# RWKV phase: the coarse levels of the inverse as 32x32 tile products, and head 1's key blocks kept in the other half

## The diff under test

- The second coarse level computes only the 32x32 tiles that it needs: the products go from one quarter of 32 rows to another (`TO_SECOND`, `TO_FIRST`), 16 matmuls of 32 columns for a product in place of 16 of 64 columns. Y is evicted and Xt is replaced over 32 columns instead of 64.
- The first coarse level uses the four 32x32 diagonal tiles of each block (`WITHIN`), 32 matmuls of 32 columns for a product in place of 16 of 64 columns. For unit 0 it stays as it was (`ALL`).
- Head 1's key Gram block is written to the other 64 partitions. Its turned keys (`AH`) and products of the inverse (`GU`) follow it. So `key_products` and `inverse_products` use all four combinations of input rows and output rows in turn, instead of two.
- The turned keys of two blocks are made at once by 8 products with a 64x64 identity, with blocks 0 and 2, in place of one 128x128 transpose for each block. Block 2 now waits for the eviction of block 1, not of block 0.
- `key_products` moves ahead of `lora_products`, with the chain's fifth state product between them, and `lora_products` waits for ScalarE's `key_rows`; `key_rows` is two copies of 256 columns instead of one of 512, and stands ahead of `factor_out`.
- The Gram products of a last window's blocks 2 and 3 are two matmuls of 64 columns instead of one of 128.

```diff
-        AH = p.sb("AH", [P, 3, 2, NBK, P])
+        AH = p.sb("AH", [P, 3, 4, NBK, C])
...
+        QB = C // 2
+        quarter = lambda cc, i: slice(cc * C + i * QB, cc * C + (i + 1) * QB)
+        side = [slice(0, QB), slice(QB, C)]
+        ALL = [(HALF[cc], slice(0, C), HALF[cc], slice(0, C)) for cc in range(2)]
+        WITHIN = [(quarter(cc, i), side[i], quarter(cc, i), side[i]) for cc in range(2) for i in range(2)]
+        TO_SECOND = [(quarter(cc, 0), side[1], quarter(cc, 1), side[0]) for cc in range(2)]
+        TO_FIRST = [(quarter(cc, 1), side[0], quarter(cc, 0), side[1]) for cc in range(2)]
...
@@ lora_products
-                        pe.wait_ge(*gr_m.now(cur[0], 4))
+                        pe.wait_ge(*tm_cp.now(cur[0], 5))
@@ turn
-                    for k, src in enumerate((AR[:, u, b], Bn[:, u, b * P:(b + 1) * P], Kt[:, u, b * P:(b + 1) * P], vT[:, u, b * P:(b + 1) * P])):
-                        last = tr(Tb[b % 2][:, k * P:(k + 1) * P], src, ident[:])
+                    for i in range(2) if b % 2 == 0 else ():
+                        for cc in range(2):
+                            for e in range(2):
+                                mm(at64(Tb[e][HALF[cc ^ e]], i), AR[HALF[e], u, b + i, HALF[cc]], ident[HALF[e], HALF[e]], start=True, stop=True)
+                    for k, src in enumerate((Bn, Kt, vT)):
+                        last = tr(Tb[b % 2][:, (k + 1) * P:(k + 2) * P], src[:, u, b * P:(b + 1) * P], ident[:])
@@ grams
-                                    a = 2 if final(c) and b >= BB else 1
...
-                                    last = mm(bank[e][HALF[cc], k0:k0 + a * C].rearrange("p (a t) -> p a t", a=a),
-                                              src[HALF[e], u, t0:t0 + C], AR[HALF[e], u, b:b + 2 * a - 1:2, HALF[cc]], start=True, stop=True)
+                                    if final(c) and b >= BB:
+                                        mm(bank[e][HALF[cc], k0 + C:k0 + 2 * C], src[HALF[e], u, t0:t0 + C], AR[HALF[e], u, b + 2, HALF[cc]], start=True, stop=True)
+                                    to = HALF[cc ^ e] if k == 0 else HALF[cc]
+                                    last = mm(bank[e][to, k0:k0 + C], src[HALF[e], u, t0:t0 + C], AR[HALF[e], u, b, HALF[cc]], start=True, stop=True)
@@ diagonal becomes blocks
+                def blocks(bank, lhs, rhs, tiles):
                     for b in range(NBK):
-                        for cc in range(2):
-                            last = mm(bank[HALF[cc], b * step:(b + 1) * step], lhs(b)[HALF[cc]], rhs(b)[HALF[cc]], start=True, stop=True)
+                        for rows, m, to, cols in tiles:
+                            last = mm(bank[to, b * C + cols.start:b * C + cols.stop], lhs(b)[rows, m], rhs(b)[rows, cols], start=True, stop=True)
@@ key_products
-                    for e in range(2):
-                        last = diagonal(Tb[0][:, e * HB:(e + 1) * HB], lambda b: GM[:, n % 3, e, b, 1], lambda b: TM[:, n % 3, e, b, 2])
+                    for b in range(NBK):
+                        for cc in range(2):
+                            for e in range(2):
+                                last = mm(at64(Tb[cc][HALF[cc ^ e]], b), GM[HALF[cc], n % 3, e, b, 1], TM[HALF[cc], n % 3, e, b, 2], start=True, stop=True)
@@ right_products
-                        diagonal(Y0[:, h * HB:(h + 1) * HB], lambda b: GM[:, n % 3, h, b, 0], lambda b: X[:, u, h, b]).then_inc(inv_pe[h].sem, 1)
+                        blocks(Y0[:, h * HB:(h + 1) * HB], lambda b: GM[:, n % 3, h, b, 0], lambda b: X[:, u, h, b],
+                               TO_SECOND if level > FINE else WITHIN if n else ALL).then_inc(inv_pe[h].sem, 1)
@@ left_products
-                        diagonal(of(G[0], h), lambda b: Xt[:, u, h, b], lambda b: Y[:, h, b]).then_inc(inv_pe[h].sem, 1)
+                        blocks(of(G[0], h), lambda b: Xt[:, u, h, b], lambda b: Y[:, h, b], WITHIN if n else ALL).then_inc(inv_pe[h].sem, 1)
...
-                        diagonal(of(G[1] if level < LEVELS - 1 else Y0, h), lambda b: Y[:, h, b], lambda b: Xt[:, u, h, b]).then_inc(inv_pe[h].sem, 1)
+                        blocks(of(G[1] if level < LEVELS - 1 else Y0, h), lambda b: Y[:, h, b], lambda b: Xt[:, u, h, b],
+                               TO_FIRST if level > FINE else WITHIN if n else ALL).then_inc(inv_pe[h].sem, 1)
@@ inverse_products (the wait for both heads now stands ahead of all of it)
-                        diagonal(G[h], lambda b: Xt[:, u, h, b], lambda b: AH[:, n % 3, h, b], step=P).then_inc(inv_pe[h].sem, 1)
+                    for b in range(NBK):
+                        for cc in range(2):
+                            for e in range(2):
+                                row = cc ^ e
+                                last = mm(G[row][HALF[cc], b * P:(b + 1) * P], Xt[HALF[row], u, e, b], AH[HALF[row], n % 3, e:3 + cc:2 + cc - e, b], start=True, stop=True)
...
@@ turned_block
-                    if b >= 2:
-                        pe.wait_ge(*tm_cp.now(n, b - 1))
+                    if b == 2:
+                        pe.wait_ge(*tm_cp.now(n, 2))
@@ step of TensorE
                     chunk(4)
+                    if cur:
+                        key_products(*cur)
+                    chunk(5)
                     if nxt:
                         lora_products(out, cur, *nxt)
-                    chunk(5)
-                    if cur:
-                        key_products(*cur)
                     chunk(6)
@@ ScalarE: half_inverse, key_rows
-                    f(Y[:].rearrange("p h b c -> p (h b c)"), Y0[:], ACT.Copy).then_inc(inv_a.sem, 1)
+                    cols = slice(0, C if level == FINE else QB)
+                    f(Y[:, :, :, cols], Y0[:].rearrange("p (h b c) -> p h b c", h=2, b=NBK)[:, :, :, cols], ACT.Copy).then_inc(inv_a.sem, 1)
...
-                    f(AH[:, n % 3, :, :, HD:P], Tb[0][:].rearrange("p (e b d) -> p e b d", e=2, b=NBK), ACT.Copy).then_inc(tm_cp.sem, 1)
+                    for cc in range(2):
+                        last = f(AH[:, n % 3, 2 + cc], wide(Tb[cc][:, 0:HB]), ACT.Copy)
+                    last.then_inc(tm_cp.sem, 1)
@@ VectorE: right_in
-                        cp(Xt[:, u, h], m_(level, 1), wide((G[1], Y0)[level - FINE][:, h * HB:(h + 1) * HB])).then_inc(inv_v[h].sem, 1)
+                        cols = slice(0 if level == FINE else QB, C)
+                        cp(Xt[:, u, h][:, :, cols], m_(level, 1)[:, :, cols],
+                           wide((G[1], Y0)[level - FINE][:, h * HB:(h + 1) * HB])[:, :, cols]).then_inc(inv_v[h].sem, 1)
```

More of the change, by code:

```diff
@@ L2820, in chain @@
                     last.then_inc(st_pe.sem, 1)
-                def diagonal(bank, lhs, rhs, step=C):
+                def blocks(bank, lhs, rhs, tiles):
                     for b in range(NBK):
-                        for cc in range(2):
-                            last = mm(bank[HALF[cc], b * step:(b + 1) * step], lhs(b)[HALF[cc]], rhs(b)[HALF[cc]], start=True, stop=True)
+                        for rows, m, to, cols in tiles:
+                            last = mm(bank[to, b * C + cols.start:b * C + cols.stop], lhs(b)[rows, m], rhs(b)[rows, cols], start=True, stop=True)
                     return last
@@ L2872, in inverse_products @@
                         pe.wait_ge(*inv_v[h].now(n))
-                        apart(pe, idle_pe)
-                        diagonal(G[h], lambda b: Xt[:, u, h, b], lambda b: AH[:, n % 3, h, b], step=P).then_inc(inv_pe[h].sem, 1)
+                    apart(pe, idle_pe)
+                    for b in range(NBK):
[3 more added lines that the diff above has]
+                                last = mm(G[row][HALF[cc], b * P:(b + 1) * P], Xt[HALF[row], u, e, b], AH[HALF[row], n % 3, e:3 + cc:2 + cc - e, b], start=True, stop=True)
+                                if (b, cc) == (NBK - 1, 1):
+                                    last.then_inc(inv_pe[e].sem, 1)
                 def crossed(bank, lhs, rhs, starts=lambda b: False, b0=0, b1=NBK):
@@ L2879, in crossed @@
                             for e in range(2):
-                                last = mm(at64(bank[cc][HALF[e]], b), lhs(b, e)[HALF[cc]], rhs(b, e)[HALF[cc]],
+                                last = mm(at64(bank[cc][HALF[e]], b), lhs(b, e, cc)[HALF[cc]], rhs(b, e, cc)[HALF[cc]],
                                           start=starts(b), stop=False, skip_group_check=True)
@@ L2891, in value_products @@
                         apart(pe, idle_pe)
-                    crossed(SO, lambda b, e: TM[:, n % 3, e, b, 1], lambda b, e: TM[:, n % 3, e, b, 2], lambda b: b == 0, b0=b0, b1=b1)
+                    crossed(SO, lambda b, e, cc: TM[:, n % 3, e, b, 1], lambda b, e, cc: TM[:, n % 3, e, b, 2], lambda b: b == 0, b0=b0, b1=b1)
                     if final(c) and b1 == NBK:
-                        crossed(out_, lambda b, e: TM[:, n % 3, e, b, 2], lambda b, e: GR[:, e, b - BB, 1], b0=BB)
```

(16 more changed lines are left out.)

## What the kernel has to compute

```python
def step(S, inp):                       # one token; S is [value, key] for each of 8 heads of 64
    r_t, w_t, k_t, v_t, kk_t, b_t = inp # b = kk * a
    sa = jnp.einsum('bhij,bhj->bhi', S, kk_t)
    S = (S * w_t[:, :, None, :] - sa[..., None] * b_t[:, :, None, :]
         + v_t[..., None] * k_t[:, :, None, :])
    return S, jnp.einsum('bhij,bhj->bhi', S, r_t)
```

## Where the time went without the edit

| | |
|---|---|
| time, median of 3 executions | 1550.42 us (1545.91 to 1550.50) |
| profiled execution, slowest core (core 5) | span 1574.1 us |
| spans of the 8 cores in it | 1528.0 to 1574.1 us |
| PE busy | 1344.8 us (85%), 12742 matmuls |
| PE weight loads | 976.2 us (62%) |
| DVE, ACT, POOL busy | 775.4, 552.7, 455.2 us |
| RWKV phase in it | about 1060 to 1540 us |

### Profiler output for the unedited kernel

One profiled execution on the slowest core, in us unless ns is written; L12 is line 12 of the kernel. 1 busy time (PEld: TensorE's weight loads), 2 busy tenths in 40 slices (PEclk: granted clock), 3 DMA queues, 4 the chain that ended last, 5 costly groups with the idle time before them and its releaser, 6 DMA issues. The chain is left out here.

```text
span 1574.1 us, 31352 instructions; the slowest of 8 cores (1528.0 to 1574.1 us)
## 1 busy us (share of the span) xinstructions
PE 1344.8 (85%) x12742; PEld 976.2 (62%) x12742; DVE 775.4 (49%) x1497; ACT 552.7 (35%) x1094; POOL 455.2 (29%) x754
## 2 busy tenths in 40 slices
PE   4899999889889996997499749588999999898868
PEld 3545445789557675764266525466777778777754
DVE  3555562422564352876266435335656667664231
ACT  4444324011110011674245315144545455544110
POOL 2100002676654652120000040005353535443100
PEclk9999888779999998999699959599999999999979
DMA  8111110454222246443625051145344433433330
GB/s 222 47 27 31 31 45 9 122 157 146 80 89 88 87 123 189 115 137 94 145 52 123 12 174 56 40 132 132 63 101 119 95 73 87 106 76 81 98 113 28
DMA packets 226984, 147.44 MB, mean 94 GB/s; under 512 B 135685, under 2 KB 210282, under 8 KB 225431
## 3 DMA queue, kind: packets, MB, share of 16 engines
q1 hardware_dynamic: 223176, 136.44, 32.5%
q0 software_dynamic: 3296, 7.58, 1.6%
q10 hardware_dynamic: 370, 1.42, 0.3%
HBM read 108.70 MB, written 36.70 MB: 92 GB/s over the span
## 5 line engine op out<-in xcount | busy, mean ns | idle before, releaser
L414 PE MATMUL z_acc<-hT,z_wg 128*128 128x424 f32 (+1 forms) x464 | 184.7, 561 | 5.4 <-DVE z_xa L651 5.4
L414 PEld LDWEIGHTS z_acc<-hT,z_wg 128*128 128x128 f32 x464 | 94.5, 206 | 90.2 <-issue 90.2
L2712 PE MATMUL r_M<-h_own,mw 128*128 128x264 f32 x384 | 110.5, 432 | 5.6 <-issue 2.8
L606 PE MATMUL z_acc<-pw_wz,z_wg 128*128 128x176 f32 (+2 forms) x352 | 83.0, 389 | 8.3 <-POOL z_wg L703 7.3
L2712 PEld LDWEIGHTS r_M<-h_own,mw 128*128 128x128 f32 x384 | 75.3, 209 | 22.6 <-issue 5.0
L606 PE MATMUL z_acc<-hT,z_wg 128*128 128x176 f32 (+2 forms) x352 | 82.1, 389 | 2.8 <-DVE z_st L1172 2.8
L2649 POOL TENSOR_TENSOR r_fine_xt<-r_fine_xt,r_fine_p 64x14 f32<-64x14 f32 (+6 forms) x224 | 78.8, 352 | 17.6
L606 PE MATMUL z_acc<-hT,pw_wukv 128*128 128x176 f32 (+2 forms) x352 | 82.8, 391 | 0.0
L1647 PE MATMUL a_S<-a_kh,a_qh 97*128 97x512 f32 (+1 forms) x128 | 69.3, 629 | 14.9 <-DMA a_kh<-kT 14.9
L2647 POOL TENSOR_TENSOR r_fine_p<-r_fine_xt,r_fine_g 64x14 f32<-64x14 f32 (+6 forms) x224 | 76.3, 341 | 17.5
L2644 POOL TENSOR_TENSOR r_fine_xt<-r_fine_g,r_fine_id 64x256 f32<-64x256 f32 x16 | 12.9, 806 | 225.0 <-DMA r_fine_g<-fine_g_d 225.0
(11 more groups left out here) (609 smaller groups left out, 3018.2 us busy)
## 6 DMA issues: line engine op xcount, KB each, us to landing
z_wg<-in_w_in SPq DMA_DIRECT2D x22, 1024.0 KB, 6.5
mw<-in_w_in SPq DMA_DIRECT2D x12, 1024.0 KB, 6.8
ra<-zT SPq DMA_DIRECT2D x32, 256.5 KB, 4.0
kT<-p_qkT SPq DMA_DIRECT2D x16, 384.0 KB, 3.6
a_kh<-kT SPq DMA_DIRECT2D x7, 768.0 KB, 6.4
z_wg<-in_w_in SPq DMA_DIRECT2D x9, 512.0 KB, 5.3
v_d<-p_vb SPq DMA_DIRECT2D x16, 256.0 KB, 3.4
a_vh<-v_d SPq DMA_DIRECT2D x8, 512.0 KB, 9.6
```

Source lines behind the costliest of these rows:

```text
L414: last = nc.tensor.matmul(acc[c][:, 0:tn], wt[:, u, k], hT[:, k, t0:t0 + tn], start=(k == 0), stop=(k == KD - 1))
L606: last = mm(acc[x % 5][:, 0:h], lhs[:, q], rhs[:, q, 0:h], start=(q == 0), stop=(q == HK - 1))
L2712: last = mm(M[:, 0:GTOK], weights[:, k], h[:, k], start=(k == 0), stop=(k == KD - 1))
```

## Timing with the edit

New time over old: 1.0295, so slower.

The changed kernel is slower: 1600.31 us (median) against 1550.42 us before; the ratio is 1.0295, with a 95% interval of 1.0252 to 1.0339. In some executions the cores of one die ran at a lower granted clock and took longer (the changed kernel at 0.80 to 0.86 instead of 0.90 to 0.92 took 1670.73 and 1714.01 us); the ratios here, and the two times given for the kernel with half of the small tiles, leave these out. The profiled execution's slowest core is core 0, with a span of 1595.2 us.

What follows compares the result with a forecast made beforehand. The prediction took TensorE to bound the RWKV phase. Savings of 32 us, less 6 us of longer DMA waits and 5 us of waiting for key copies, left about 21 us: 1529 us, range 1511 to 1545.

Steps and rivals of the forecast that it cites:

- TensorE bounds the phase: RWKV phase: TensorE, busy all 30.00 us from 1300 to 1330 us, sets the time, so TensorE time removed comes off the step.
- The first level is neutral: First coarse level's three products: 64 records a unit, double, with halved columns; roughly neutral, nothing won at 15 to 20 ns.
- Four tiles in turn save 12 us on the inverse products and 6 on the key products: Over 16 units: inverse products from 30.9 us to about 20 or less, key products from 17.8 to 11.6 us.
- The second level saves 14 us: Second coarse level's two products, about 18.4 us each: same count, halved columns, 11 to 12 us each, a gain of 14.
- The turned keys cost the same: Turned keys: 512 records at 12 us replace 64 transposes, 20.0 us busy with overlap, taking close to the same from the queue.
- The first input products' wait for the key copies gives back 5 us: First input products now wait for ScalarE's key copies: some 0.3 us a step, or 5 us in all, lost.
- Waits for the inverses' DMA grow by 6 us: TensorE's waits for inverses returning by DMA, 11.4 us in 6 places before, grow by say 6 us.
- 32 were forecast: Savings on key products, inverse products and the second coarse level: together 32 us over 16 units.
- The strongest way to slower: First level's doubled records cost 18 us a product, 54 in all, against 32 saved; about 1575 us; slower had chance 0.10.

## Afterwards

### Why the prediction was wrong

The prediction was 1529 us, a gain of 21; the kernel took 1600.31 us against 1550.42, 3% slower (ratio 1.0295, 1.0252 to 1.0339).

**The main cause** is that TensorE runs out of instructions. The first coarse level's three products were split into twice as many matmuls on 32x32 tiles, which run so fast that the blocks of 16 KB in which instructions arrive do not keep up. Over 15 steps of the phase, as means over the cores, TensorE's waits without a visible cause rose from 2.1 to 34.6 us; of all these waits in the phase, 229 of 251 on the 8 cores ended 1.2 to 1.7 us after such a block had landed. With that level alone back on whole 64x64 tiles, and all the rest of the change kept, the kernel took 1556.49 us (ratio 1.0022, 0.9989 to 1.0055) and the waits were 10.3 us. With the small tiles kept but half of them left out, so that the instructions were as few as that, it took 1550.35 and 1550.63 us.

The 15 steps grew from 383 to 424 us, and nearly all of it is in TensorE's waits (22.6 to 62.0 us): 32 us more for instructions, 13 for ScalarE's copies of the turned keys, and 6 less for a DMA. Outside the waits the time stayed at 361 to 362 us, though the products were cheaper at the same clock. This fits a fall of the granted clock: in the 15 steps its mean went from 0.98 to 0.91, which is about 75 us at 1.2 GHz instead of 2.4 (twice 0.09 of 424 us) against 15 us (twice 0.02 of 383), and costs at most half the difference, 30 us. It fell around the longer waits for instructions: with one of 3.19 us it was 0.67 and 0.64 in two stretches of 10 us. How the loss divides between waits and clock, and whether the waits alone lowered the clock, was not isolated.

Point by point:

- *TensorE bounds the phase, so time that it saves comes off the step until another engine or a DMA ends last.* This is the step that failed. A third limit, the arrival of TensorE's own instructions, was not thought of, though the page before lists their queue (103 blocks; 118 after).
- *The first level is neutral, if a record can't go much under the 15 to 20 ns of a four-tile record.* Here that limit came in: the term put at nothing cost 44 us (1600.31 against 1556.49 with the level whole). The records did go under: at full clock and without a pause they took 9 to 11 ns, and the level's three products 1.95 us a unit where whole tiles took 2.99, a gain of 1 us a step. But at that pace the 256 instructions of a block, 128 records with their loads, last 1.2 to 1.4 us, and blocks start no closer than 3.27 us apart.
- *Four tiles in turn save 12 us on the inverse products and 6 on the key products.* Nearly right: timed from record to record over 15 steps, with the first level whole against before, 24.9 us became 13.4 and 14.3 became 9.5.
- *The second level saves 14 us.* Mis-sized: about 8.5 (13.8 to 9.1 us for one product, 3.8 us less for the group that holds the other). Half the columns are not half the price; a record went from 30.9 to 20.4 ns.
- *The turned keys cost the same.* They cost 5.7 us more: 9.0 became 12.0 us for the keys, and the first transpose behind them, on the whole array again, went from 6.5 to 9.2.
- *The first input products' wait for the key copies gives back 5 us.* It was 13 us over 14 steps. But with a piece of the output merge moved into it the changed kernel still took 1600.13 us, and with the first level whole 1559.21 instead of 1556.49: the wait turned into others, those for VectorE above all (8.1 to 17.8 us with the level whole).
- *Waits for the inverses' DMA grow by 6 us.* They shrank, from 7.4 to 1.6 us as a mean over the cores. Longer steps alone don't do that: in the kernel before with the first level's matmuls cut into two of 32 columns, whose 15 steps took 428 us, they were 6.7. Why they shrank was not found.
- So even without the split the gain would have been missed, as the 1556.49 us show. These rows give 19 us of savings where 32 were forecast. With the level whole, as means over the cores, TensorE's time outside its waits fell by 8 us over 15 steps (361 to 352; on core 6, where the clock was 0.98 and 0.99, 360 to 345), and its waits grew by 16 (22.6 to 38.4): 13 more for the key copies, 8 for instructions, 6 less for the DMA.
- *The strongest way to slower, 1575 us: 32-row tiles no faster than 64-row ones.* The side was right, the mechanism was not. It describes that other kernel, the one before with the level's 64x64 matmuls each cut into two of 32 columns: it took 1600.46 us, at 30 ns a record of either width, with no more waits for instructions than before.

The Trainium skill, "TensorEngine Tiling (Array Packing)", section "Instruction Overhead", says that a matmul has some 60 cycles of overhead, so that very few columns take as long as about 60. By that rule halving 64 columns on the same tiles gains little, and the 29.9 ns of a record of 32 columns against 30.9 for 64 agree.

The Trainium skill, "Runtime: NRT & Kernel Launch", section "Instruction fetch mechanics", says that instructions are fetched in blocks of 16 KiB, 256 instructions, and that the fetch is hidden because they are dispatched more slowly than it fills. Both sizes agree with the trace (1.93 MB and 30379 instructions in 118 blocks). That the fetch is hidden does not hold here: TensorE waited 34.6 us in 15 steps, nearly all of it for blocks, and the measurement decides.

### What to carry to other kernels

When a change splits matmuls into smaller ones, count instructions as well as array time: in a dense stretch, see how long 128 records with their loads last (the 256 instructions of a block here) and compare it with the spacing of the instruction blocks in the trace. A pause in the middle of a product that depends on nothing, put down to "issue", is the sign. And a saving on an engine that is busy all the time is only a bound. Here, with the first level whole, some 19 us saved on products met 16 us of new waits and the time did not fall, and filling the largest of these waits by reordering only handed it to the next.

### What the runs showed of the hardware

- TensorE resumed 1.2 to 1.7 us after a block of its instructions had landed (229 of 251 waits). Blocks of 256 instructions started 3.27 us apart at the least; at full clock a record with its load on 32x32 tiles, four in turn, took 9 to 11 ns.
- On 64x64 tiles, two in turn, a record of 32 columns took 29.9 ns and one of 64 columns 30.9; with four in turn, records of 64 columns took 16 to 20 ns, and of 128 columns 28 to 30 ns (55.6 with two). These times include the hand-over to the next product.
- Long merge pieces between short records did not shorten the waits for instructions (33.8 against 34.6 us).
